# Three changes to a decoder layer: a deeper norm stage, a pool mixer by tiles, and an earlier load of the mix tile

## What was changed

In stage 1 the squares, the norm and the transposes become three functions, with two transposes ahead of a norm, three xTt, four xt and two sq buffers, squares in four parts, and buffer records for each part of a tile. In the pool mixer a function does the sums, the small matmuls and the scaling of one tile of 512 positions; it is called after the projection of the next tile, the scaling goes to ScalarE, and the four stores stand at the end. In stage 3 the load of the second hn stands before the final norm of the first tile.

```diff
@@ -299,17 +299,17 @@
                         reads=[srcB[kc], rsB, CB], writes=[dstB[kc]])
 
         with ExitStack() as s1:
-            xt = [(sb(s1, f"xt{i}", [128, D], F32), Buf()) for i in range(3)]
-            xTt = [(sb(s1, f"xTt{i}", [128, KC, 512], F32), bufs(KC)) for i in range(2)]
-            sq = sb(s1, "sq1", [128, KC, 512], BF16)
-            sqB = [Buf()]
+            xt = [(sb(s1, f"xt{i}", [128, D], F32), Buf()) for i in range(4)]
+            xTt = [(sb(s1, f"xTt{i}", [128, KC, 512], F32), [bufs(4) for _ in range(4)]) for i in range(3)]
+            sqs = [(sb(s1, f"sq1_{i}", [128, KC, 512], BF16), bufs(4)) for i in range(2)]
             xnt = [(sb(s1, f"xnt{i}", [128, KC, 512], BF16), bufs(KC)) for i in range(2)]
             rsr = Ring([(sb(s1, f"rs1_{i}", [128, 512], F32), Buf()) for i in range(2)])
             def s1_transpose(i):
-                xT, xTB = xTt[i % 2]
+                xT, xTB = xTt[i % 3]
+                sq, sqB = sqs[i % 2]
                 for b in range(4):
                     gb = i * 4 + b
-                    xb, xbB = xt[gb % 3]
+                    xb, xbB = xt[gb % 4]
                     k.dma("sp", xb[:], xh[gb * 128:(gb + 1) * 128, :], writes=[xbB])
                     for j in range(4):
                         bank, bB = psum.next()
@@ -320,18 +320,47 @@
                                 reads=[xbB, CB], writes=[bB])
                         copy_op(evac_eng(), xT[:, 4 * j:4 * j + 4, b * 128:(b + 1) * 128],
                                 bank[:, :].rearrange("p (q n) -> p q n", q=4),
-                                reads=[bB], writes=xTB[4 * j:4 * j + 4])
+                                reads=[bB], writes=[xTB[j][b]])
                 if i >= 4:
-                    k.dma("pool", dview(xT_d, (i - 4) * 512, (i - 3) * 512), xT[:], reads=xTB)
+                    k.dma("pool", dview(xT_d, (i - 4) * 512, (i - 3) * 512), xT[:],
+                          reads=[xTB[j][b] for j in range(4) for b in range(4)])
+
+            def s1_squares(i):
+                xT, xTB = xTt[i % 3]
+                sq, sqB = sqs[i % 2]
+                for b in range(4):
+                    k.op("act", lambda b=b: nc.scalar.activation(sq[:, :, b * 128:(b + 1) * 128],
+                                                               xT[:, :, b * 128:(b + 1) * 128], AF.Square),
+                         reads=[xTB[j][b] for j in range(4)], writes=[sqB[b]])
+
+            def s1_norm(i):
+                xT, xTB = xTt[i % 3]
+                sq, sqB = sqs[i % 2]
+                xn, xnB = xnt[i % 2]
+                bank, bB = psum.next()
+                for kc in range(KC):
+                    k.op("pe", lambda kc=kc: nc.tensor.matmul(bank[:, :], ones[:], sq[:, kc, :],
+                                                             start=(kc == 0), stop=(kc == KC - 1)),
+                         reads=sqB + [CB], writes=[bB])
+                rs, rsB = rsr.next()
+                k.op("act", lambda: nc.scalar.activation(rs[:], bank[:, :], AF.Sqrt, bias=epst[:], scale=1.0 / D),
+                     reads=[bB, CB], writes=[rsB])
+                k.op("dve", lambda: nc.vector.reciprocal(rs[:], rs[:]), reads=[rsB], writes=[rsB])
+                for kc in range(KC):
+                    k.op("dve", lambda kc=kc: nc.vector.scalar_tensor_tensor(
+                        out=xn[:, kc, :], in0=xT[:, kc, :], scalar=gvec[:, kc:kc + 1], in1=rs[:],
+                        op0=ALU.mult, op1=ALU.mult), reads=xTB[kc // 4] + [rsB, CB], writes=[xnB[kc]])
+                k.dma("pool", dview(xnT_d, i * 512, (i + 1) * 512), xn[:], reads=xnB)
 
             s1_transpose(0)
+            s1_transpose(1)
+            s1_squares(0)
             for i in range(8):
+                if i + 2 < 8:
+                    s1_transpose(i + 2)
                 if i + 1 < 8:
-                    s1_transpose(i + 1)
-                xT, xTB = xTt[i % 2]
-                xn, xnB = xnt[i % 2]
-                norm_fm(xT, xTB, 0, xn, xnB, 512, sq[:], sqB, rsr)
-                k.dma("pool", dview(xnT_d, i * 512, (i + 1) * 512), xn[:], reads=xnB)
+                    s1_squares(i + 1)
+                s1_norm(i)
         k.barrier()
 
         if stages >= 2:
@@ -358,14 +387,49 @@
 
             with ExitStack() as sp_:
                 uT = sb(sp_, "uT", [128, 4, 2064], F32)
-                uTB = bufs(4)
+                uTB = [bufs(5) for _ in range(4)]
                 T = [(sb(sp_, f"pT{i}", [128, 2064], F32), Buf()) for i in range(2)]
                 pooled = sb(sp_, "pooled", [128, 4, 2048], BF16)
-                pooledB = bufs(4)
+                pooledB = [bufs(4) for _ in range(4)]
                 t16 = sb(sp_, "t16", [128, 16], F32)
                 t16B = Buf()
-                mo = [(sb(sp_, f"mo{i}", [128, 2048], BF16), Buf()) for i in range(2)]
+                mo = [(sb(sp_, f"mo{i}", [128, 2048], BF16), Buf()) for i in range(4)]
                 k.dma("pool", wsl[:, :, 0:512], w_in[:, 0:512].rearrange("(k p) n -> p k n", p=128), writes=wslB)
+
+                def pool_tile_post(kt):
+                    lo, hi = 16 + 512 * kt, 16 + 512 * (kt + 1)
+                    for c in range(4):
+                        w = 2 << c
+                        rd = [uTB[c][kt + 1]] + ([uTB[c][kt]] if True else [])
+                        cur, curB = uT[:, c, :], rd
+                        for stp in range(c + 1):
+                            sh = 1 << stp
+                            st_ = lo - w + 2 * sh
+                            dT, dB = T[stp % 2]
+                            k.op("dve", lambda cur=cur, st_=st_, sh=sh, dT=dT: nc.vector.tensor_tensor(
+                                out=dT[:, st_:hi], in0=cur[:, st_:hi], in1=cur[:, st_ - sh:hi - sh], op=ALU.add),
+                                reads=curB, writes=[dB])
+                            cur, curB = dT[:, :], [dB]
+                        k.op("dve", lambda cur=cur: nc.vector.scalar_tensor_tensor(
+                            out=pooled[:, c, lo - 16:hi - 16], in0=cur[:, lo:hi], scalar=1.0 / w, in1=uT[:, c, lo:hi],
+                            op0=ALU.mult, op1=ALU.subtract), reads=curB + rd, writes=[pooledB[c][kt]])
+                        if kt == 0:
+                            k.op("dve", lambda cur=cur: nc.vector.tensor_tensor(
+                                out=t16[:], in0=cur[:, 16:32], in1=rcnt[:, c, :], op=ALU.mult),
+                                reads=curB + [C2], writes=[t16B])
+                            k.op("dve", lambda: nc.vector.tensor_tensor(
+                                out=pooled[:, c, 0:16], in0=t16[:], in1=uT[:, c, 16:32], op=ALU.subtract),
+                                reads=[t16B] + rd, writes=[pooledB[c][kt]])
+                    for c in range(4):
+                        m, mB = mo[c]
+                        bank, bB = psum.next()
+                        k.op("pe", lambda: nc.tensor.matmul(bank[:, :], poolw[:, c, :],
+                                                           pooled[:, c, lo - 16:hi - 16], start=True, stop=True),
+                             reads=[pooledB[c][kt], C2], writes=[bB])
+                        k.op("act", lambda: nc.scalar.activation(
+                            m[:, lo - 16:hi - 16], bank[:, :], AF.Copy, scale=gvec[:, 64 + c:65 + c]),
+                            reads=[bB, CB], writes=[mB])
+
                 for i in range(3, 8):
                     xn, xnB = load_xn(i)
                     c0, n = (496, 16) if i == 3 else (0, 512)
@@ -376,37 +440,12 @@
                             k.op("pe", lambda kc=kc: nc.tensor.matmul(
                                 bank[:, 0:n], wsl[:, kc, c * 128:(c + 1) * 128], xn[:, kc, c0:c0 + n],
                                 start=(kc == 0), stop=(kc == KC - 1)), reads=[xnB] + wslB, writes=[bB])
-                        copy_op(evac_eng(), uT[:, c, off:off + n], bank[:, 0:n], reads=[bB], writes=[uTB[c]])
+                        copy_op(evac_eng(), uT[:, c, off:off + n], bank[:, 0:n], reads=[bB], writes=[uTB[c][i - 3]])
+                    if i >= 5:
+                        pool_tile_post(i - 5)
+                pool_tile_post(3)
                 for c in range(4):
-                    w = 2 << c
-                    cur, curB, lo = uT[:, c, :], uTB[c], 0
-                    for stp in range(c + 1):
-                        sh = 1 << stp
-                        dT, dB = T[stp % 2]
-                        k.op("dve", lambda cur=cur, lo=lo, sh=sh, dT=dT: nc.vector.tensor_tensor(
-                            out=dT[:, lo + sh:2064], in0=cur[:, lo + sh:2064], in1=cur[:, lo:2064 - sh], op=ALU.add),
-                            reads=[curB], writes=[dB])
-                        cur, curB, lo = dT[:, :], dB, lo + sh
-                    k.op("dve", lambda cur=cur: nc.vector.scalar_tensor_tensor(
-                        out=pooled[:, c, :], in0=cur[:, 16:2064], scalar=1.0 / w, in1=uT[:, c, 16:2064],
```

(24 more changed lines are left out.)

## The program it belongs to

```python
xn   = rms_norm(x, g_mix)                     # D = 2048
proj = xn @ w_in                              # u_pool (512) | q | k | v (1536 each)
# pool_mixer: 4 groups of 128 channels, windows 2, 4, 8, 16
pooled[g] = causal_mean(u_pool[g], w) - u_pool[g]
y_pool    = (pooled[g] @ pool_w[g]) * pool_scale
h = x + concat([y_pool, dilated_attention(q, k, v)]) @ w_out
hn = rms_norm(h, g_ffn)
h = h + (silu(hn @ w_gate) * (hn @ w_up)) @ w_down      # D_FF = 5632
h = h + sigmoid(rms_norm(h, g_ple) @ w_pg) * (p @ w_pp)
y = rms_norm(h, g_final)
```

## Where the time went without the edit

| what | value |
|---|---|
| time, three runs | 4266.49, 4520.06 and 4859.36 us |
| profiled execution, own time | 4295.67 us |
| its span, slowest core | 4294.4 us |
| busy: TensorE, VectorE, ScalarE | 80%, 24%, 12% of the span |
| chain of waits: TensorE, DMA, VectorE | 73%, 10%, 8% |
| DMA share and rate from 110 to 220 us (stage 1) | 0.90, 260 GB/s |
| DMA share and rate from 0 to 110 us (stage 1) | 0.63, 193 GB/s |
| granted clock, 380 to 420 us and 420 to 440 us (pool mixer) | 0.78 and 0.50 of full speed |
| TENSOR_TENSOR of 128x512 f32 on VectorE (line 684) | 692 ns |
| idle of TensorE ahead of line 675 put down to hn<-mixT_d | 142.3 us, over both tiles |

### Profiler output for the unedited kernel

How to read it: one execution, slowest core, us unless ns; L and a number is a source line. 1 busy time by engine, 2 the same in 40 slices (tenths; PEclk the granted TensorE clock), 3 DMA queues, 4 the chain that set the end, 5 groups by cost and what they waited for, 6 DMA issues and landing times.

```text
span 4294.4 us, 41944 instructions; the slowest of 8 cores (4213.2 to 4294.4 us)
## 1 busy us (share of the span) xinstructions
PE 3432.3 (80%) x16580; PEld 1619.6 (38%) x16580; DVE 1033.3 (24%) x1426; ACT 528.0 (12%) x669; POOL 248.8 (6%) x231
## 2 busy tenths in 40 slices
PE   4425388878879096999999996829799999999694
PEld 3312134434444042444444442314244444444242
DVE  4543112414242213111111114321301110111324
ACT  3320011112111002000000002110100000000212
POOL 0000100000000000000000000000000010000000
PEclk7767699989989598999999997969899999998686
DMA  6873987786855652555755462654255575545231
GB/s 189 261 202 95 165 187 193 184 211 171 208 172 177 164 89 40 79 73 62 92 79 79 54 76 41 92 198 59 39 79 73 68 86 79 79 58 64 38 44 79
DMA packets 592526, 480.75 MB, mean 112 GB/s; under 512 B 80464, under 2 KB 567760, under 8 KB 586192
## 3 DMA queue, kind: packets, MB, share of 16 engines
q0 software_dynamic: 413488, 237.16, 39.4%
q1 hardware_dynamic: 178848, 240.92, 18.4%
HBM read 614.53 MB, written 58.72 MB: 157 GB/s over the span
## 4 chain that ended last, share of the span: by engine, by line
PE 73%; DMA 10%; DVE 8%; ACT 3%; another core or an unknown queue 2%; issue 2%; DVEq 0%; SPq 0%; POOL 0%; ACTq 0%; POOLq 0%
PE bank L675 55%; PE bank L487 12%; DMA xn<-xnT_d 6%; PE bank L288 2%; DVE hn L296 2%; DVE rs L294 1%; ACT R L284 1%; DVE xnt L296 1%; PE bank L376 1%; ACT sq L284 1%; DVE hT L296 1%; DMA hn<-mixT_d 1%; DVE densum L600 1%; DMA wsl<-w_in 1%
## 5 line engine op out<-in xcount | busy, mean ns | idle before, releaser
L675 PE MATMUL bank<-hn,wr 128*128 128x512 bf16 x7680 | 1701.7, 385 | 204.0 <-DMA hn<-mixT_d 142.3
L675 PEld LDWEIGHTS bank<-hn,wr 128*128 128x128 bf16 x7680 | 759.9, 99 | 1139.8 <-issue 302.1
L487 PE MATMUL bank<-xn,wsl 128*128 128x512 bf16 (+1 forms) x3072 | 691.8, 383 | 158.9 <-DMA xn<-xnT_d 109.3
L675 PE MATMUL bank<-R,wr 128*128 128x512 bf16 x2944 | 662.2, 388 | 6.5 <-DVE R L706 6.5
L487 PEld LDWEIGHTS bank<-xn,wsl 128*128 128x128 bf16 x3072 | 296.5, 100 | 503.6 <-issue 202.0
L675 PEld LDWEIGHTS bank<-R,wr 128*128 128x128 bf16 x2944 | 292.8, 99 | 370.4 <-issue 76.3
L706 DVE TENSOR_TENSOR R<-sg,bank 128x512 bf16<-128x512 f32 x176 | 121.0, 688 | 1102.2 <-PE bank L675 1093.0
L684 DVE TENSOR_TENSOR hT<-bank,hT 128x512 f32<-128x512 f32 x192 | 132.8, 692 | 841.8 <-PE bank L675 831.4
L704 ACT ACTIVATE sg<-bank 128x512 f32<-128x512 f32 x176 | 95.5, 594 | 1399.7 <-PE bank L675 1399.7
L288 PE MATMUL bank<-R,ones 128*128 128x512 bf16 x192 | 71.8, 556 | 134.1 <-ACT R L284 134.1
L318 PE MATMUL bank<-identf,xt 128*128 128x128 f32 x512 | 77.9, 322 | 90.6 <-DVE xTt L277 41.5
(11 more groups left out here) (73 smaller groups left out, 1438.5 us busy)
## 6 DMA issues: line engine op xcount, KB each, us to landing
xn<-xnT_d SPq DMA_DIRECT2D x77, 2048.0 KB, 10.5
wr<-w_gate POOLq DMA_DIRECT2D x44, 1024.0 KB, 9.4
wr<-w_up POOLq DMA_DIRECT2D x44, 1024.0 KB, 13.7
wr<-w_down POOLq DMA_DIRECT2D x32, 1408.0 KB, 15.1
xt<-xh SPq DMA_DIRECT2D x32, 1024.0 KB, 11.1
wsl<-w_in POOLq DMA_DIRECT2D x36, 512.0 KB, 19.1
xnT_d<-xnt POOLq DMA_DIRECT2D x8, 2048.0 KB, 13.5
xT_d<-xTt POOLq DMA_DIRECT2D x4, 4096.0 KB, 30.7
```

Of the source, the lines that this page charges most:

```text
L487: k.op("pe", lambda kc=kc: nc.tensor.matmul(bank[:, 0:n], wsl[:, kc, wc:wc + 128], xn[:, kc, c0:c0 + n], start=(kc == 0), stop=(kc == KC - ...
L675: k.op("pe", lambda kk=kk, s_=s_: nc.tensor.matmul(bb[s_][0][:, :], wv[:, kk, ocol:ocol + 128], src[:, kk, s_ * 512:(s_ + 1) * 512], start ...
```

## Timing with the edit

Change in run time: -1.7%.

| | before | after |
|---|---|---|
| median of ten runs | 4416.32 us | 4211.0 us |
| lowest run | 4249.34 us | 4173.68 us |
| ratio, after to before | | 0.983, 95% interval 0.9761 to 0.9899 |
| profiled execution, own time | 4295.67 us | 4182.01 us |
| its span, slowest core | 4294.4 us | 4180.9 us |

The kernel became faster by 1.7%, about 72 us of 4266.49, the lowest of the three runs shown before. The interval, 1.0% to 2.4%, leaves open whether it is more than 2%. In some executions some cores were granted a lower clock (0.82 from 3800 to 4160 us on cores 2 and 3 of the profiled execution of before, 0.89 to 0.94 on its other cores), so the ratio compares executions without this, the last stretch of before is read without those two cores, and one experiment is read on cores 4 to 7 alone.

The account below looks back on a forecast made before the run. The page puts 73% of the chain of waits on TensorE, but the change acts where TensorE waits for others. From 4266.49 us, -22 (stage 1) + 5 (mixer) - 39 (switch) = -56 us: about 4215 us, range 4165 to 4270.

Parts of the forecast that it names:

- a change within 2%: Whole kernel: the outcome given chance 0.78, against 0.18 for faster by over 2% and 0.04 for slower.
- the two other terms: Pool mixer, put at 5 us worse, and tile switch, put at 38 to 40 us less.
- Stage 1, forecast -22: Norm of stage 1: ones-matmuls leave the loop of 34.1 us a tile, giving 20 to 25 us over the tiles.
- The period of 28 us: Norm of stage 1: time per tile once ScalarE squares the next tile while TensorE sums this one, before the DMA limit.
- a limit by DMA: Later tiles of stage 1: DMA share of 0.90, with transposed x stored too, allows only about 31 us a tile.
- the forecast's own 6 us: Norm of stage 1: the sixteen ones-matmuls, 6.0 us a tile, leave the loop.
- Mixer, forecast +5: Pool mixer: four unoverlapped stalls of about 11 us, 44 against 52 us of tail; with restarts and late stores, 5 us worse.
- Tile switch, forecast -39: Switch to the second tile: TensorE's 39.9 us wait for the mix tile goes by loading it earlier, saving 38 to 40 us.
- The wait for hT: Tile switch: four groups of matmuls run from PSUM while hT still lands; no wait for it was counted.
- a lower granted clock after the switch: After the tile switch: with the mixer's stalls it could eat the gains, ending at about 4300 us; chance of slower 0.04.

## Review

### Why the time fell by 1.7%, and where the forecast was off

The main cause is stage 1, with 45.6 us, where the whole is 72 us by the ratio and 78 us by the sum of the stretches. Its norm is a loop of ScalarE (squares, root), TensorE (sixteen matmuls with ones, which sum the squares) and VectorE (reciprocal, scalings). Now ScalarE squares a tile while TensorE still sums the one before, so 6 us of ones-matmuls leave a loop of 34.1 us per tile. With stage 1 alone put back the ratio was 0.9927 in place of 0.983, and the stage took 291.0 us in place of 244.6. The rest is the switch from the first to the second tile of the last stage, -34.4 us, and the mixer, +1.5 us.

The forecast was a gain of 56 us, 1.3%, about 4215 us (4266.49 - 56 is 4210.5); a change within 2% was held likeliest. The ratio says 1.7% (1.0% to 2.4%), which on the same run of 4266.49 us makes 4194 us. The sum was short by 16 us by the ratio and by 22 by the stretches: stage 1 was put at half its size, and the two other terms came near for reasons that are partly luck.

**Stage 1, forecast -22, measured -45.6: the step that failed.** The period of 28 us was foreseen, and so was the reason that it isn't less: ScalarE's square of the next tile stands ahead of the root in ScalarE's order. But the forecast then set it aside for a limit by DMA, and left out the end of the stage.

- That the DMA share of 0.90 would allow no less than about 31 us a tile (34.1 x 0.90) was wrong. It takes the 260 GB/s at that share for 90% of a ceiling, which would be 289 GB/s. After, the same window moved 315 GB/s at 0.97, and the period was 28 us, with no DMA in the late tiles' chain of waits. The share was no linear measure of what was left; elsewhere in the kernel before it reads 1.28 at 213 GB/s. The stores of xT_d take 20.5 to 42.0 us to land and nothing waits for them while there is a third buffer; with two buffers a copy did wait, 14.1 us, and the whole stage still lost only 6 us. The Trainium skill's "DMA: Bandwidth & Descriptors", section "Specifications", gives some 358 GB/s as the HBM limit of a core; no run here reached it in such a window, and 315 GB/s lies below it.
- The end of the stage wasn't in the sum. With transposes two tiles ahead, the norm of the last tile but one no longer waits for transposes: it follows at 14.1 us where it took 34.1. That is 20 us; the first norm ends 3.7 us later in return (74.4 and not 70.7 us, means of 8 cores). The five periods between give 5 x 5.8 = 29 us, and 29 + 20 - 3.7 is the 45 measured.

Without the limit by DMA, the forecast's own 6 us over seven tiles would have made 42 us, near the 45.6. That would have been partly luck, as only five periods got shorter and the end gave the rest.

Depth and order are not the same cause. With the depth kept and the squares put back to their own tile the stage gave 10 us; with the squares ahead and the depth of before it gave 39.6. The two don't add up: the shallower loop ends its first norm 8.9 us sooner than the deep one, but has six periods of 28 us and one norm at 14.1 us, where the deep one has five and two. So depth on top of the order is worth 6 us.

**Mixer, forecast +5, measured +1.5.** The mechanism held: cutting the work into four tiles overlaps nothing, because the small matmuls of a tile, which wait for VectorE, stand ahead of the next projection in TensorE's order. With those matmuls one tile later in the program two of the four stalls went, and the stretch fell by 26 us, from 160.7 to 134.4. The Trainium skill's "TensorE: Matmul & The Clock Gate", section "The mechanism", has matmuls start and end in strict order; the traces here agree, as no projection passes a small matmul that waits. On the slowest core of either profile the mixer lost 5.0 us from the first full projection to the end (110.4 to 115.4 us), as forecast; the stretch differs by up to 16 us between cores of one execution (152.1 to 168.4 before), so 1.5 and 5 can't be told apart.

**Tile switch, forecast -39, measured -34.4: near by luck.** The load of the second mix tile (the attention's and the mixer's output, which w_out multiplies) was moved ahead of the first tile's final norm. That TensorE's wait for it would go was right, and with the load put back where it was the switch took 242.1 us again. Two errors in the size went against each other.

- The wait was read too small. The 39.9 us of the forecast are the load's time from issue to landing; TensorE stood 48.9 us on that core, 49.7 in the mean, and 1.2 us with the change. That is 48.5 us gained.
- The wait for hT, the tile that the products are added into, was put at nothing. That TensorE could run four groups of w_out matmuls while hT lands was right, and they took 28 us. It was wrong that hT would be there by then: its load is issued only when the stores of the output are, 7 to 10 us after TensorE has begun, and takes 28.5 to 33.6 us. TensorE waits 7.7 to 16.1 us for it, mean 11.7, and restarts with its matmuls 0.43 us apart, twice the usual, for 3 to 6 us. From the first to the last, the w_out matmuls of the tile took 13 us longer (125.4 us, and 112.4 before); 48.5 less 13 leaves 35.5, and the work ahead of these matmuls got 1 us longer. With half of hT left out the wait is gone, and the switch falls to 194.1 us, 48 below before.

**The clock gave nothing that shows.** The forecast feared a lower granted clock after the switch. The stretch behind it took 1239.5 us before and 1240.1 after, so no such loss is there; the stretch from the mixer to the first final norm is 2306.8 and 2307.0 us.

### What to carry to other kernels

A loop across engines can be shortened by taking a producer out of its own iteration and doing it one ahead; buffers without that order gave 10 us here, the order without the added depth 40. Price the first and the last iterations apart from the period: they held 16 of 45 us. Work cut into tiles overlaps only if each engine's own order lets it, so what waits must stand behind independent work in the program; and where one load is moved away, look for the next one that the same work needs. A load's time in the chain of waits is not the engine's wait: read the idle time of the engine itself.

### What the hardware showed that was not expected

- A core's DMA moved 315 GB/s over 110 us at a share of 0.97, loads and stores together, where 260 GB/s had shown 0.90. A later load of 8 MB took 33.6 us on the profiled core, which is 8.39 MB / 33.6 us = 250 GB/s; beside it ran the end of a store, a load of 2 MB of weights and two of 128 KB.
- After the 16 us of waiting at the switch TensorE's matmuls came 0.43 us apart for about 5 us and at half that afterwards: the granted clock was 0.50 in the stretch with the wait and the restart and 1.00 behind it, the lower of the two levels, 1.2 GHz, and then 2.4 (windows as above, granted clock third from the end).

```profile
2844.00:2860.00 16.00, 5.17 (x12) 1.71 (x13) 5.25 (x8) 0.00 (x0) 0.00 (x0) 0.50 1.13 257
2861.00:2900.00 39.00, 39.00 (x183) 17.66 (x181) 7.57 (x11) 0.00 (x0) 2.29 (x2) 1.00 0.40 54
```

  Such a restart is a cost that a wait has beside its length: here an estimate of 2.7 us, from 5.4 us at half the pace.
